# Expert weights of a mixture-of-experts layer: one DMA queue, or gate and up on ScalarE's and down on SyncE's

## The diff under test

From expert 10 on, gate and up are issued by ScalarE, on its own queue, right after the SiLU that follows gate and up of the expert two before. SyncE goes on issuing every down, and all of the last expert (63). Sizes, slots and what each transfer waits for stay as they were; passes beyond the first, which run only when an expert has over 32 tokens, keep SyncE's queue.

```diff
             def load_expert(e, parity, gate_up_free, down_free):
 
-                gate_up_free()
-                for k, name in enumerate(("w_gate_2", "w_up_2")):
-                    gate_or_up(name, e, ring[:, 3 * parity + k, :], gate_up_landed[parity])
+                if gate_up_free is not None:
+                    gate_up_free()
+                    for k, name in enumerate(("w_gate_2", "w_up_2")):
+                        gate_or_up(name, e, ring[:, 3 * parity + k, :], gate_up_landed[parity])
                 down_free()
                 down(e, ring[:, 5 - 3 * parity, :], down_landed[parity])
...
-            def load_further_experts(first, rounds, before=0):
+            def load_further_experts(first, rounds, before=0, first_pass=False):
 
                 with sp.Fori(0, rounds) as r:
                     for i in range(GROUP):
                         taken = before + first + GROUP * r + (GROUP - 1 + i)
-                        load_expert(GROUP * r + (first + GROUP + i), i % 2, hidden_taken(taken), down_taken(taken))
+                        load_expert(GROUP * r + (first + GROUP + i), i % 2,
+                                    None if first_pass else hidden_taken(taken), down_taken(taken))
...
             for e in range(9, 3 * GROUP):
-                load_expert(e, e % 2, hidden_taken(e - 1), down_taken(e - 1))
-            load_further_experts(2 * GROUP, ROUNDS - 4)
+                load_expert(e, e % 2, hidden_taken(e - 1) if e == 9 else None, down_taken(e - 1))
+            load_further_experts(2 * GROUP, ROUNDS - 4, first_pass=True)
             for i in range(GROUP - 1):
                 e = NE - GROUP + i
-                load_expert(e, i % 2, hidden_taken(e - 1), down_taken(e - 1))
+                load_expert(e, i % 2, None, down_taken(e - 1))
             load_last_expert()
...
-            def expert_rounds(rounds, base):
-
-                with act.Fori(0, rounds) as r:
+            def load_gate_up(e, parity):
+
+                for k, name in enumerate(("w_gate_2", "w_up_2")):
+                    act.dma_start(ring[:, 3 * parity + k, :],
+                                  t[name][0, bass.ds(e, 1)].rearrange("e (p c) f -> p (e c f)", c=KD)).then_inc(
+                        gate_up_landed[parity], 16)
+
+            def expert_rounds(first, rounds, base, loads):
+
+                with act.Fori(first, rounds) as r:
                     for i in range(GROUP):
                         silu_gate(base + r, i)
+                        if loads:
+                            load_gate_up(GROUP * r + (i + 2), i % 2)
                         drain_down(base + r, i)
 
-            expert_rounds(ROUNDS - 1, 0)
+            expert_rounds(0, 2, 0, False)
+            expert_rounds(2, ROUNDS - 1, 0, True)
             act.wait_ge(routing_ready, 1)
...
             for i in range(GROUP - 1):
                 silu_gate(ROUNDS - 1, i)
+                if i == 0:
+                    load_gate_up(NE - 2, 0)
                 drain_down(ROUNDS - 1, i)
```

More of the change, by code:

```diff
@@ L1097, in _ @@
                 with act.Fori(1, PASSES) as p:
-                    expert_rounds(ROUNDS, ROUNDS * p)
+                    expert_rounds(0, ROUNDS, ROUNDS * p, False)
                 act.wait_ge(sum_in_psum, ALL_SUMS)
```

## The computation

```python
def hier_moe(x, w_group, b_group, w_expert, b_expert, w_gate, w_up, w_down):
    """Top-1 expert group, then top-2 experts within it; SwiGLU experts. x: (B,T,D)."""
    ...
    def run_block(args):
        xb, e = args
        h = jax.nn.silu(xb @ w_gate[e]) * (xb @ w_up[e])
        return h @ w_down[e]

    ys = lax.map(run_block, (xs, blk_expert)).reshape(P, D)
    y = jnp.zeros((N, D), x.dtype).at[slot_tok].add(ys * slot_gate[:, None])
    return y.reshape(B, T, D)
```

## Baseline

| | |
|---|---|
| time, median of 3 runs | 1382.94 us (1382.86 to 1394.32) |
| profiled execution: time, span | 1383.03 us, 1381.2 us |
| TensorE (PE) busy | 1038.6 us, 75% |
| VectorE (DVE), ScalarE (ACT) busy | 454.7 us, 297.3 us |
| DMA, whole span | 464.35 MB, 336 GB/s |
| chain that ended last | DMA 48% (ring <- in_w_up 47%), PE 41%, DVE 7% |

### Profiler output for the unedited kernel

The page is one execution under the profiler, slowest core; times in us unless marked ns, Lnnn a source line. Parts: engine busy times, 40 slices in busy tenths (PEclk is TensorE's granted clock), DMA queues, the critical chain, the costliest instruction groups (busy, mean ns, idle before and its releaser), DMA issues.

```text
span 1381.2 us, 21744 instructions
## 1 busy us (share of the span) xinstructions
PE 1038.6 (75%) x9279; PEld 669.5 (48%) x9279; DVE 454.7 (33%) x1004; ACT 297.3 (22%) x625; POOL 36.1 (3%) x34
## 2 busy tenths in 40 slices
PE   8898999999999988565766757667565756657565
PEld 6897777788866544232323324233232423324232
DVE  4567685686954421110111111011110111111112
ACT  5535343553833211010110100010010110100000
POOL 0000101011102000000000000000000000000000
PEclk9999999999999999897888988788897988988887
DMA  9462164404566799999999999999999999999996
GB/s 325 138 243 70 45 217 168 163 24 154 183 270 279 252 424 427 426 424 427 427 425 427 427 425 427 427 424 427 426 425 428 426 424 428 427 424 428 427 424 265
DMA packets 71237, 464.35 MB, mean 336 GB/s; under 512 B 6874, under 2 KB 15892, under 8 KB 38548
## 3 DMA queue, kind: packets, MB, share of 16 engines
q1 hardware_dynamic: 70400, 461.00, 81.5%
q10 hardware_dynamic: 788, 2.66, 0.6%
HBM read 462.59 MB, written 1.05 MB: 336 GB/s over the span
## 4 chain that ended last, share of the span: by engine, by line
DMA 48%; PE 41%; DVE 7%; ACT 2%; issue 1%; SPq 1%; POOL 0%; DVEq 0%; ACTq 0%
DMA ring<-in_w_up 47%; PE bank L1882 15%; PE bank L2332 14%; PE bank L1840 2%; PE bank L1864 2%; PE bank L1923 2%; PE bank L1950 2%; DVE ring_lo L1180 1%; PE bank L2352 1%; SPq L582 1%; PE bank L1976 1%; DVE qk L1139 1%; DVE ring_lo L1185 1%; PE bank L1898 0%; DVE small L1328 0%
## 5 line engine op out<-in xcount | busy, mean ns | idle before, releaser
L2332 PE MATMUL bank<-ring,expert_area 128*32 128x256 f32 x3840 | 315.6, 496 | 214.5 <-DMA ring<-in_w_up 214.5
L2332 PEld LDWEIGHTS bank<-ring,expert_area 128*32 128x32 f32 x3840 | 144.7, 137 | 378.1 <-DMA ring<-in_w_up 234.5
L1882 PE MATMUL bank<-ring_lo,xt_hi 128*128 128x512 f32 (+3 forms) x660 | 206.7, 382 | 1.3 <-ACT wide L841 0.8
L1727 DVE TENSOR_TENSOR expert_area<-expert_area,bank 128x128 f32<-128x128 f32 x64 | 18.3, 286 | 461.1 <-ACT expert_area L1070 461.1
L1070 ACT ACTIVATE expert_area<-bank 128x128 f32<-128x128 f32 x64 | 17.7, 277 | 610.5 <-PE bank L2332 610.5
L2352 PE MATMUL bank<-ring,consts 128*32 128x256 f32 x1952 | 118.0, 382 | 26.8 <-DVE consts L1729 26.8
L1882 PEld LDWEIGHTS bank<-ring_lo,xt_hi 128*128 128x128 f32 x660 | 120.0, 190 | 21.2 <-issue 3.2
L1882 PE MATMUL bank<-ring_lo,xt_lo 128*128 128x512 f32 (+3 forms) x276 | 103.5, 375 | 0.0
L2352 PEld LDWEIGHTS bank<-ring,consts 128*32 128x32 f32 x1952 | 60.1, 109 | 67.0 <-DVE consts L1729 20.1
L1733 DVE COPY consts<-bank 32x256 f32<-32x256 f32 x63 | 26.5, 421 | 130.7 <-PE bank L2352 130.7
L2421 PE MATMUL bank<-consts,expert_area 128*128 128x512 f32 x120 | 55.1, 601 | 16.2 <-DVE consts L1734 16.2
(11 more groups left out here) (300 smaller groups left out, 1204.0 us busy)
## 6 DMA issues: line engine op xcount, KB each, us to landing
ring<-in_w_down SPq DMA_DIRECT2D x60, 2048.0 KB, 24.8
ring<-in_w_gate SPq DMA_DIRECT2D x59, 2048.0 KB, 18.4
ring<-in_w_up SPq DMA_DIRECT2D x58, 2048.0 KB, 22.9
ring<-in_moba_w_kv SPq DMA_DIRECT2D x4, 2048.0 KB, 8.1
ring<-in_moba_w_in SPq DMA_DIRECT2D x4, 2048.0 KB, 8.2
ring<-in_w_in SPq DMA_DIRECT2D x3, 2048.0 KB, 7.9
ring<-in_mla_w_uq SPq DMA_DIRECT2D x4, 1152.0 KB, 5.7
ring<-in_mla_w_o SPq DMA_DIRECT2D x2, 2048.0 KB, 8.0
```

Source lines behind the costliest of these rows:

```text
L1882: last = nc.tensor.matmul(dst, x[at], w[:, c, :], start=(piece == 0 and c == 0 and w is hi and x is xt_hi), stop=(piece == 1 and c == per ...
L2332: last = nc.tensor.matmul(hidden_in[SLOTS * j:SLOTS * j + SLOTS, :], picked[:, c, SLOTS * i:SLOTS * i + SLOTS], both[:, :, c, j // 2, j % ...
```

## On the chip

Change in run time: +0.69%.

The kernel with two queues takes 1393.64 us (1392.91 to 1394.18, 4 runs) against 1383.34 us (4 runs, three from 1382.86 to 1383.73 us and one of 1394.32 us). By the medians that is 10.3 us more; the ratio is 1.0069 with a 95% interval of 1.0047 to 1.0090. One run in four of the kernel before, and one of 35 later ones (1394.21 us), took as long as the changed kernel does every time; what made these two runs long is not known. The profiled execution took 1394.18 us, its span is 1392.4 us.

The account below looks back on a forecast made before the run. Expert weight transfers, filling the DMA engines at 426 GB/s, were taken as the bound. Stream end near 1368 us less 8.9 us gives 1359, plus a 32.1 us chain 1391 (1389 by packets); forecast 1390 us, range 1379 to 1397.

Parts of the forecast that it names:

- The stream stays full at the same rate: Expert weight transfers: with two queues the DMA engines stay full at 426 GB/s, last byte near 1368 us as before.
- The rival on the faster side: Weight stream: two queues hide gaps between transfers, 1.5% of 880 us giving back 13 us; faster by over 1%: 0.09.
- ScalarE's issues cost nothing: ScalarE between activation and drain: two issues take about 0.7 us in a 3 us gap, at no cost.
- Downs land ahead of their own gate and up, and these run late: Landing order: each down lands before its gate and up, which run later against the stream's end; expert 62's up 10 us later.
- Gate and up of the last expert run beside those of 62: Stream's end: two queues share the engines, so only the rest of expert 63, 1.8 transfers, follows 62's up.
- equal shares of the engines: Two queues at the stream's end: each gets an equal share, 62's up lands at about 1359 us, end at 1391 us.
- shares by packets: Two queues at the stream's end: alternative in which gate and up get more of the engines, end at 1389 us.
- Both sums: End of the kernel: 62's landing plus TensorE's 32.1 us chain, 1391 us with equal shares or 1389 us by packets.
- 1.8 transfers, 8.9 us at the full rate: Stream's end: what is left of expert 63 after expert 62's up lands, putting that landing at about 1359 us.
- the chain behind it: TensorE after gate and up of expert 62 land: 32.1 us of work that waits for no transfer, unchanged.
- strongest way to slower: Stream's end: SyncE's queue served ahead, 62's gate and up land last at 1368, end about 1400 us; slower by over 1%: 0.15.

## Afterwards

### Why the prediction was right, and where its terms were off

**The main cause.** The change moves no bytes and leaves the stream full; it makes the last gates and ups land later against the end of the stream, with an almost unchanged chain on TensorE behind them. Gate and up of expert 62, the last but one, were multiplied from 1361.10 us on and not from 1349.10 us, 12.0 us later, and 31.3 us of work followed as 32.1 us had before. With one queue again for the last five experts alone, and two for the 48 before them, the kernel took 1384.19 us, a ratio of 1.0006 (0.9996 to 1.0015): so all of the 10.3 us but at most some 2 us is in the order of the last transfers. With two queues from expert 42 on, for 21 experts, it was 1392.70 us, nearly the whole loss, so it is no cost of so much per expert.

**The stream stays full at the same rate: right.** From 483 to 1310 us both kernels have a DMA share of 1.01 and 426 GB/s, and from 700 to 1280 us both moved 247.22 MB. The Trainium skill's page "DMA: Bandwidth & Descriptors" says under "Issuing engines are not separate DMA queues" that transfers issued by different engines run on the same 16 DMA engines, and that issuing from several saves only the issuing time; by that rule a second queue brings no bandwidth, and the trace agrees, with 426 GB/s on either side. The rival on the faster side, that two queues hide gaps between transfers, found no gap to hide: the share was 1.01 before the change.

**ScalarE's issues cost nothing: right.** The kernel in which ScalarE issued gate and up of 48 experts took 1384.19 us, no slower beyond the noise than the one without.

**Downs land ahead of their own gate and up, and these run late: borne out by the landings.** By median landing times, a down landed some 4.9 us behind its up before and 1.3 us ahead of it after. The change of 6.2 us is a little more than one transfer (2048 KB at 426 GB/s, 4.92 us), so by this estimate about one transfer more has landed by the time an up has. With the two other parts of the loss (the next two points) taken out, the kernel took 1387.81 us against 1383.42 us; the 4.4 us left fit, and expert 61 begins 4.15 us late there. That the downs alone make this part is argued from the landings and shown by no run: a kernel that issued them some 11 us later starved TensorE of downs (34 waits, 217.9 us from 700 us on) and took 1416.16 us, which leaves the question open.

**Gate and up of the last expert run beside those of 62: right.** With gate and up of 63 put behind 62's on ScalarE's queue, the kernel took 1390.62 us, 3.0 us back, and 62 began 17.2 us after 61 in place of 20.9 us.

**The steps that missed: how the queues share, what else stands in the queue, and two terms of the sum.** The prediction took equal shares of the engines for its main sum, 1391 us, and shares by packets only as the second, 1389 us. The trace shows equal numbers of packets. These are the two queues (q10 is ScalarE's, q1 SyncE's: packets, MB, share) of the changed kernel from 1344 to 1346 us, with work in both:

```profile
q10 hardware_dynamic: 37, 0.56, 65.6%
q1 hardware_dynamic: 37, 0.30, 36.0%
```

These are 37 packets each, but 15 KB apiece for gate and up and 8 KB for down: so the queue with the larger packets gets about two thirds of the engines. From 1340 to 1342 us, while ScalarE's queue also held the smaller packets of another transfer, it was 46 packets and 0.48 MB beside 49 packets and 0.40 MB: the counts stay nearly level, and the bytes go by the size of the packets. The Trainium skill's page "DMA: Bandwidth & Descriptors" says under "Queues, rings and completion order" that each DMA engine goes round the queues that have work, a packet at a time; the equal counts agree.

Shares by packets gave 1389 us, and the time was 1393.64 us. What the sum lacked was the row of the final gain, 512 KB, that ScalarE loads just ahead of gate and up of 62. In the kernel before it had ScalarE's queue to itself and landed in 9.3 us; in the changed one it stood in the line of the weights and landed in 25.2 us. Loaded before the two-queue stretch instead, on top of the last expert's gate and up put behind, it gave a further 2.8 us: 1387.81 us, with 62 beginning 15.05 us after 61. The row's bytes alone are 1.2 us at 426 GB/s (an estimate), so part of its price is not explained.

Two more terms were off. Both sums end with the span of the profile, and the time is 1.8 us longer than that (1383.03 against 1381.2 us before the change). And the prediction counted 1.8 transfers, 8.9 us at the full rate, after 62's up. From 1361.1 to 1370 us the trace has

```profile
DMA packets 329, 2.34 MB, mean 263 GB/s; under 512 B 44, under 2 KB 44, under 8 KB 44
```

which is 1.1 transfers, at 263 GB/s and not 426, and so much the same 8.9 us. The sum had too many transfers at too high a rate, and the two errors cancelled. That 62's up was forecast to land at 1359 us, near the 1361.10 us at which it was used, and that the whole came near at 1390 us, is therefore luck in part. The order, and the chain behind it, were drawn rightly.

So the 10.3 us are about 3.0 us for the last expert's gate and up beside those of 62, 2.8 us for the row, and 4.4 us for the steady shift, in which a gate and up land behind one transfer more, each taken as a difference of two medians.

**The prediction's strongest way to slower, SyncE's queue served ahead, so that 62's gate and up land last: did not happen.** They were in use at 1361 us with 1.1 transfers still to come.

### What to carry to other kernels

Here the transfers filled the DMA engines, and a second queue changed only the order in which they landed. In such a case ask which transfer starts the last chain of work, and what the second queue puts ahead of it. One queue in the order of use was the right order at the end of this stream, and going back to it for the last five experts was enough to win back the loss (1384.19 us against 1383.27 us). Before an engine's queue takes a stream, look for the small transfers that it already issues: 512 KB ahead of the wrong matrix cost 2.8 us.

### What was not expected

The order took time to turn. With only the last five experts on two queues the loss was 3.4 us, and TensorE waited 16.6 us for downs, which stood in SyncE's backlog while gate and up went past; with 21 experts on two queues the loss was there almost whole, at 1392.70 us.

The last bytes of a transfer can come slowly on a full stream. From 1350 to 1360 us in the changed kernel, the 10 us before gate and up of 62 were in use, ScalarE's queue moved its last 0.79 MB, and SyncE's queue had most of the engines:

```profile
q1 hardware_dynamic: 337, 3.44, 81.6%
q10 hardware_dynamic: 60, 0.79, 18.5%
```

A share of 18.5% is the time of three of the 16 engines. A reading that fits is that most engines had done their part of gate and up of 62 and served SyncE's queue, and a few lagged behind. That is argued from the shares; no run here separated the engines.
